# HGRN2 stage of a decoder step: two VectorE steps change places and the state outputs become one matmul per chunk

### What is the reference?

```python
def hgrn2_mixer(x, s0, lb, w_in, norm_g, w_out):
    proj = (x @ w_in).astype(f32)
    q, fz, i_in, g = jnp.split(proj, [HG_WIDTH, 2 * HG_WIDTH, 2 * HG_WIDTH + HG_HEADS * HG_DV], axis=-1)
    q = jax.nn.silu(q)
    logf = jnp.logaddexp(jnp.log(lbf), jnp.log1p(-lbf) + jax.nn.log_sigmoid(fz))
    k = -jnp.expm1(logf)
    o, s_fin = hgrn2_chunked(heads(q), heads(k), heads(i_in), heads(logf), s0)
    o = rmsnorm(o, norm_g).reshape(bsz, t, HG_HEADS * HG_DV) * jax.nn.silu(g)
    return o.astype(x.dtype) @ w_out, s_fin

def step(s, inp):                      # one chunk of 64 tokens
    bcum = jnp.cumsum(gc, axis=1)
    o_inter = jnp.einsum('bthk,bhkv->bthv', qc * jnp.exp(bcum), s)
    decay = jnp.exp(jnp.where(causal, diff, -jnp.inf))
    att = jnp.einsum('bthk,bshk,btshk->bhts', qc, kc, decay)
    o_intra = jnp.einsum('bhts,bshv->bthv', att, vc)
    s_new = jnp.exp(btot)[..., None] * s + jnp.einsum('bshk,bshv->bhkv', k_dec, vc)
    return s_new, o_inter + o_intra
```

### What was edited?

Three edits, all in the HGRN2 stage. On VectorE, `causal(g, 3)`, which needs the finest level of `A`, moves from behind the query's gating to a place ahead of the scaling of `hO` and of `split(p + 1, 0)`. Also on VectorE, `split(p + 2, 0)` moves from behind the `sS` loop to a place ahead of it. On TensorE, the product of the state `hS` with `inQ` is one matmul with 128 columns of `hS` as its stationary operand, where it was two with 64 columns each.

```diff
--- before.py
+++ after.py
@@ -1937,6 +1937,8 @@
                         q = G.at("T", e)
                         dve.wait_ge(hg["fill"], q + 1)
                         dve.tensor_copy(hO[:, e, SEQ:NT], hg_bank(q)[:, 0:NS]).then_inc(hg["void_dve"], 1)
+                    if 0 <= g < HH:
+                        causal(g, len(LEVELS))
                     if 0 <= e < HH:
                         dve.wait_ge(hg["squares"], e + 1)
                         link(dve.scalar_tensor_tensor(out=hO[:, e, :], in0=hgG[e % 2][:], scalar=vec[:, V_HG:V_HG + 1],
@@ -1953,8 +1955,6 @@
                                           ALU.mult, ALU.add)
                         dve.wait_ge(gate_out, g0 + 2 * h + 1)
                         dve.tensor_tensor(hgQ[b][:], hgQ[b][:], t2[:], ALU.mult).then_inc(gated, 1)
-                    if 0 <= g < HH:
-                        causal(g, len(LEVELS))
                     if 0 <= e < HH:
                         G.emptied_of(dve, "N", e)
                         dve.reciprocal(rT[:], rT[:]).then_inc(hg["inverse"], 1)
@@ -1996,6 +1996,8 @@
                                                           in1=add, op0=ALU.mult, op1=ALU.add))
                         dve.nop().then_inc(hg["state"], 1)
                         dve.nop().then_inc(hg["void_dve"], 2)
+                    if h < HH:
+                        split(p + 2, 0, KD)
                     if 0 <= g < HH:
                         for f in range(2):
                             q = G.at("B", (g, f))
@@ -2010,8 +2012,6 @@
                             link(ins)
                             dve.nop().then_inc(hg["void_dve"], 1)
                             dve.nop().then_inc(hg["s_state"], 1)
-                    if h < HH:
-                        split(p + 2, 0, KD)
                     if h < HH:
                         dve.wait_ge(hg["exps"], EXPS * h + 1 + len(LEVELS))
                         dve.tensor_tensor(dgQ[:], dgQ[:], hgQ[b][:, 0:SEQ], ALU.mult)
@@ -2467,10 +2467,8 @@
                 pe.wait_ge(hg["scaled_pool"], (2 + len(LEVELS)) * (h + 1))
                 for n in range(1, NHC):
                     t = n // 2
-                    for v in range(2):
-                        values = slice(HC * v, HC * (v + 1))
-                        ins = pe.matmul(hg_bank(q + n % 2)[values, t * HC:(t + 1) * HC], hS[:, n - 1, values],
-                                        inQ[e][:, n * HC:(n + 1) * HC], start=False, stop=True, skip_group_check=True)
+                    ins = pe.matmul(hg_bank(q + n % 2)[:, t * HC:(t + 1) * HC], hS[:, n - 1, :], inQ[e][:, n * HC:(n + 1) * HC],
+                                    start=False, stop=True, skip_group_check=True)
                     if n >= NHC - 2:
                         ins.then_inc(hg["fill"], 1)
 
```

### What did one profiled run look like?

One profiled execution on the slowest core, in us unless ns is written; L12 is line 12 of the kernel. 1 busy time (PEld: TensorE's weight loads), 2 busy tenths in 40 slices (PEclk: granted clock), 3 DMA queues, 4 the chain that ended last, 5 costly groups with the idle time before them and its releaser, 6 DMA issues.

```text
span 2629.5 us, 49754 instructions
## 1 busy us (share of the span) xinstructions
PE 2486.3 (95%) x21021; PEld 2384.2 (91%) x21021; DVE 1265.6 (48%) x1775; ACT 834.5 (32%) x1204; POOL 605.9 (23%) x606
## 2 busy tenths in 40 slices
PE   6999999788989999999999999999998999999998
PEld 6999999678975999999999999989997959999997
DVE  4552543924445543344443344466665465443444
ACT  3322231533222322222333133256663232221221
POOL 4589748230200200001211010322112103000002
PEclk8999999898999999999999999999998989999998
DMA  8245444452263333233443333333232533332331
GB/s 158 81 160 127 119 124 134 127 171 85 80 232 113 88 89 106 78 96 96 139 121 110 90 105 106 87 95 87 83 98 59 192 130 104 88 108 77 95 104 57
DMA packets 479670, 289.15 MB, mean 110 GB/s; under 512 B 22352, under 2 KB 467024, under 8 KB 478480
## 3 DMA queue, kind: packets, MB, share of 16 engines
q1 hardware_dynamic: 473760, 280.66, 36.3%
q0 software_dynamic: 848, 1.89, 0.7%
q10 hardware_dynamic: 4896, 4.20, 0.5%
HBM read 258.86 MB, written 27.85 MB: 109 GB/s over the span
## 4 chain that ended last, share of the span: by engine, by line
PE 81%; DVE 10%; ACT 4%; issue 2%; DMA 2%; POOL 0%; SPq 0%; DVEq 0%; ACTq 0%; POOLq 0%
PE lin L2552 68%; PE mis L2146 3%; DVE w_lo L1600 2%; ACT w_hi L1221 1%; DMA raw<-in_s_w_glu_dram 1%; PE mis L2265 1%; DVE rstd L1613 1%; DVE hS L1995 1%; DVE sS L2006 1%; PE mis L2250 1%; DVE a_lo L1606 1%; DMA raw<-in_xattn_w_q_dram 1%; PE mis L2200 1%; PE lin L2265 1%; PE mis L2422 0%
## 5 line engine op out<-in xcount | busy, mean ns | idle before, releaser
L2552 PE MATMUL lin<-a_hi,w_hi 128*128 128x260 f32 x3584 | 1027.2, 287 | 45.6 <-DVE w_lo L1600 41.4
L2552 PE MATMUL lin<-a_lo,w_hi 128*128 128x260 f32 x3584 | 1018.0, 284 | 0.0
L2552 PE MATMUL lin<-a_hi,w_lo 128*128 128x260 f32 x3584 | 1017.3, 284 | 0.0
L2552 PEld LDWEIGHTS lin<-a_hi,w_hi 128*128 128x128 f32 x3584 | 680.4, 190 | 55.2 <-DVE w_lo L1600 39.3
L1600 DVE TENSOR_TENSOR w_lo<-raw,w_hi 128x1024 fp32r<-128x1024 f32 (+1 forms) x328 | 494.9, 1509 | 441.6 <-ACT w_hi L1221 439.9
L2552 PEld LDWEIGHTS lin<-a_lo,w_hi 128*128 128x128 f32 x3584 | 681.0, 190 | 0.2
L2552 PEld LDWEIGHTS lin<-a_hi,w_lo 128*128 128x128 f32 x3584 | 681.1, 190 | 0.0
L2552 PE MATMUL lin<-h_hi,w_hi 128*128 128x260 f32 x2048 | 580.5, 283 | 8.5 <-DVE h_lo L1822 3.3
L2552 PE MATMUL lin<-h_hi,w_lo 128*128 128x260 f32 x2048 | 579.9, 283 | 0.0
L2552 PE MATMUL lin<-h_lo,w_hi 128*128 128x260 f32 x2048 | 579.3, 283 | 0.0
L1221 ACT ACTIVATE w_hi<-raw 128x1024 fp32r<-128x1024 f32 (+1 forms) x328 | 364.6, 1111 | 346.1 <-PE lin L2552 306.1
(11 more groups left out here) (429 smaller groups left out, 2538.8 us busy)
## 6 DMA issues: line engine op xcount, KB each, us to landing
raw<-in_ffn_w_in_dram SPq DMA_DIRECT2D x176, 512.0 KB, 3.8
raw<-in_ffn_w_out_dram SPq DMA_DIRECT2D x64, 704.0 KB, 4.6
kc<-in_cache_mem_k_dram SPq DMA_DIRECT2D x32, 512.0 KB, 5.1
vc<-in_cache_mem_v_dram SPq DMA_DIRECT2D x16, 1024.0 KB, 7.2
raw<-in_hg_w_in_dram SPq DMA_DIRECT2D x32, 512.0 KB, 4.1
raw<-in_xattn_w_kv_dram SPq DMA_DIRECT2D x16, 512.0 KB, 4.2
raw<-in_s_w_glu_dram SPq DMA_DIRECT2D x16, 512.0 KB, 4.3
raw<-in_xattn_w_q_dram SPq DMA_DIRECT2D x16, 512.0 KB, 5.1
```

The lines of the kernel that those rows point to most:

```text
L2552: ins = pe.matmul(lin[:, j, half, 0:HT], w[:, j, k, :], x[:, k, cols], start=k == 0 and u == 0, stop=k == kt - 1 and u == 2)
```

### How fast was the old version?

| what | value |
|---|---|
| median of three runs | 2631.88 us (2629.56 to 2635.07) |
| profiled execution, its own time | 2631.88 us |
| its span in the profile | 2629.5 us |
| TensorE matmul busy | 2486.3 us, 95% of the span |
| VectorE busy | 1265.6 us, 48% |
| ScalarE busy | 834.5 us, 32% |
| chain that ended last, by engine | PE 81%, DVE 10%, ACT 4% |
| mean granted TensorE clock | 0.973 |

### What was expected?

Each HGRN2 turn was taken to be bound by one loop through three engines. 3.7 us in each of six full turns, 22 us, plus 1 to 2 us in the first turns: about 24 us slower, 2656 us, range 2646 to 2668.

### Faster or slower?

New time over old: 1.0067, so slower.

The kernel after the change takes 2653.27 us (median of 5 runs, 2641.09 to 2654.63), 21.4 us more than the 2631.88 us of before, a median of 5 runs as well. The ratio is 1.0067, 95% interval 1.0042 to 1.0093. Its profiled span is 2651.8 us at a mean granted clock of 0.970. The HGRN2 stage, from its first weight chunk to the first chunk of the projection behind it, went from 289.70 us (1717.83 to 2007.53) to 310.74 us (1718.88 to 2029.62): 21.0 us, nearly all of the difference.

What follows compares the result with a forecast made beforehand.

Steps and rivals of the forecast that it cites:

- The first move delays hgQ: In each HGRN2 turn, VectorE's split waits for the finest level of A and hgQ starts late: 3.0 us lost a turn.
- TensorE's wait ahead of the third chunk: In each turn TensorE stands idle some 2 us before chunk 2, inside hgQ's 3.0 us delay.
- The second move: At the turn's end, sS must still end before the next chunk and the roots come behind it: another 0.7 us a turn.
- The merged matmuls halve 1.03 us: TensorE's outputs, 1.03 us, are halved, but the 0.71 us wait behind them means nothing is saved except in the last turn.
- More idle may cost clock here and there: On TensorE, more idle may lower the clock in places; given no size, it only widened the upper side of the range.
- The case for a faster kernel: If roots do not delay the next chunk, split returns 2.8 of 3.0 us, merged matmuls 0.5: near 2630 us; faster 0.03.

### Why the prediction held, and which of its terms did not

The prediction was 2656 us, slower by 24 us; the kernel takes 2653.27 us where it took 2631.88, ratio 1.0067 (1.0042 to 1.0093). The main cause is the first move: `causal`, VectorE's masked copy into the attention matrix, for the finest level of `A`, put ahead of the scaling of `hO` and of the third chunk's split, the VectorE step without which TensorE cannot start that chunk. With that move alone the kernel took 2648.05 us against 2628.79 measured beside it, ratio 1.0073; with everything but that move it took 2630.61, ratio 1.0002. A turn, below, is one pass of the stage's loop over heads; the five in the middle of the stage are compared.

- **The first move delays hgQ, VectorE's first operation on the projected query, by 3.0 us a turn, and the chain from it to the next turn's first chunk has no slack.** Right. TensorE computes the finest level only behind the second chunk, so VectorE waits for it, and causal, the scaling and the split then stand ahead of hgQ. hgQ starts 2.9 us later. With the move alone every one of the five turns takes 38.4 to 38.5 us in place of 35.6, and seven turns with the move come to about 20 us.
- **TensorE's wait ahead of the third chunk lies inside that delay.** Right for the kernel with the first move alone: TensorE lost 2.1 us there and still waited 0.7, 0.7 and 0.8 us for VectorE at the end of the turn. Even a lower clock behind that wait was covered: in three of the five turns the third chunk took 7.5 us in place of 5.9, and the turn was no longer. But the wait is not harmless in every order. With the whole change but hgQ ahead of causal again, so that the split alone was late, the kernel took 2641.82 us, ratio 1.0038. With the whole change but the split ahead of causal again, and hgQ late by 1.8 us, it took 2650.28 us, about as long as with both late: the idle time then gathered behind the last chunk, and the next turn's first chunk ran at a granted clock of 0.70 to 0.86 in four of the five turns. So either half of the move costs time by itself, and the two do not add up.
- **The second move, the next turn's split ahead of sS (the loop over the sample states), costs another 0.7 us a turn, since split and sS take as long as before and the roots (TensorE's small products that wait for sS) come behind them.** The order was right, the size wrong. Split and sS together took 3.94 us in the new order and 4.57 in the old, which pays for the roots: with the second move and the merged product, a turn at full clock takes 35.59 us, against 35.55 before. The other four turns of that kernel took 36.3 to 37.1 us, with the roots or the first chunk at a lower clock. That the roots hold back the next chunk is shown by the changed kernel with the roots moved behind it: 37.3 to 37.5 us in three turns and 38.0 and 38.2 in two, against 38.5 to 39.7 with the roots ahead.
- **The merged matmuls halve 1.03 us.** Wrong. With 128 columns the product took 1.77 us, where two of 64 columns took 1.03. It did not matter, as TensorE waits for sS right behind it: with the merged product alone the ratio was 0.9989 (0.9973 to 1.0005) and the turns were unchanged.
- **More idle may cost clock here and there.** Right that it costs, and larger than "here and there". Four of the five turns take 39.1 to 39.7 us where the first takes 38.5, with the roots at 1.2 us in place of 0.7 or the first chunk at 6.8 to 7.0 us in place of 5.9. The mean is 39.2 us, 0.7 more than with the first move alone, which is the size that the prediction gave the second move for another reason. A term that was too high and one left open made up for each other; that the sum came so close is in part luck. The length of the idle time alone does not decide: with the first move alone TensorE waits longer in a turn (4.4 us in one at full clock, against 3.8), and over the five turns its clock fell only in the third chunk, where VectorE's chain covered it.
- **The case for a faster kernel** asked that the roots not hold back the next chunk. They do. With them out of the way the kernel took 2641.39 us, ratio 1.0050: the second move then gave back about 1.1 us a turn against the first move alone, not 2.8.

What stays open is why the new order of split and sS is 0.6 us shorter on VectorE. The split itself is 0.2 us of it. In the old order it starts while a GpSimd multiplication is still under way (1906.29 + 1.28, the split at 1907.20); in the new order it starts just ahead of one, and that one takes 1.75 us where those before it take 0.74. No run here parts the two engines. Open too is how much of the spread of 2641 to 2655 us is the clock: the two shortest runs have a mean granted clock of 0.975 and the others 0.970 to 0.972, but where in the kernel it fell is known for the profiled run alone.

### What carries over to other kernels?

Before an operation is moved up on an in-order engine, look up when its input is made: everything behind it now waits for that too, and here one 0.44 us copy put ahead of a split and of the head of a 20 us chain cost 2.9 us in every turn. An early start is worth something only if nothing behind it is gated by the work that was pushed back; the roots, not the split, decided what the second move could give. Where TensorE has waits of 1 to 2 us in every turn, count what it may lose at the lower clock behind them as a term of its own, and see whether it is TensorE or another engine that sets the time there: under VectorE's chain the lower clock cost nothing here.

### What did the runs show of the hardware?

- **Two products of 64 columns beat one of 128.** 28 matmul records with a 128x64 stationary tile took 1.03 us, and each lasted 222 ns, so they start (1.03 - 0.222) / 27 = 30 ns apart, 60 ns a pair. 14 with a 128x128 tile, 275 ns each, start (1.77 - 0.275) / 13 = 115 ns apart. All have 64 moving columns, and the granted clock was 1.00 in both. The Trainium skill (TensorE: Matmul & The Clock Gate, LDWEIGHTS) has the time of a weight load grow with its columns, as columns over 1.2 GHz, an estimate of 107 ns for 128 columns and 53 ns for 64, and the Trainium skill (TensorEngine Tiling (Array Packing), Key Properties) lets different tiles load and multiply in parallel. The trace agrees with that reading, 115 ns and 60 ns a pair, and the weight loads' own records, 192 ns and 138 ns in the median, lie 54 ns apart, as the estimates do; no run here changes the load alone.
- **The clock fell behind short waits, and not each time.** Behind waits of 1.74 and 1.04 us the roots ran at a granted clock of 0.50 and the next chunk of 48 matmuls took 8.09 us at 0.70, where a chunk at 1.00 takes 5.9. A mean of 0.70 lies between the two levels, 1.2 and 2.4 GHz: part of the chunk ran at each. With the first move alone, the same wait of 2.1 us was followed by a chunk at 0.77 in three turns and at 1.00 in two. In the kernel before, with waits of 0.71 and 0.86 us in every turn, one first chunk of the five ran at 0.77 (7.52 us).
